# Decode scores from keys turned in 32 x 32 blocks on VectorE and taken in sixteen small TensorE tiles

## Chip, cores and metric

One core of one Trainium2 chip; everything is float32. The metric is the device time of one execution in microseconds, as the median of the runs shown. A run computes the whole step: a prompt of 256 tokens and eight samples of eight tokens each with 2048 cached positions.

## What is computed

One inference step of a single-layer decoder with two mixers in parallel. The change lies in the samples' attention. **MoBA** attends to a sample's own block and to the three past blocks of 256 keys whose mean score is highest; **NSA** combines compressed keys, 16 selected blocks of 64 keys and a window of 512. The past rows come from paged caches.

```python
# MoBA: gate from block means, top 3 blocks, softmax over them and the own block
gate = einsum('bthd,bnhd->bthn', q, kmean)
_, top = lax.top_k(where(arange(nb) < own, gate, NEG_INF), 3)
o_a = gathered_block_attn(q, k, v, concat([top, own]), ok, offset, MOBA_BLOCK, slopes)
# NSA: compressed attention gives importances, which select 16 blocks of 64 keys
ck, cv = compress(k_cmp), compress(v_cmp)            # gelu(flat @ w1 + b1) @ w2 + b2
p_cmp = softmax(q @ ck.T * scale); o_cmp = p_cmp @ cv
imp = einsum('btkgn,nj->btkj', p_cmp, overlap)
o_sel = gathered_block_attn(q, k_sel, v_sel, top_k(imp, 16), ok, offset, SEL_BLOCK, slopes)
```

The scores of all past keys are taken densely and masked afterwards. A cached key row lies with the position on the partition and the head's 64 dimensions along it, while a product on TensorE sums over partitions: keys have to be turned before they can be scored.

## The kernel before

Four blocks run one after another: front (projections), prompt, decode, back (output projection and FFN). The change touches `decode_block` (L1015 on) and a few lines of the other three. Each engine has a program of its own, written by hand, and semaphores tie them together; no scheduler orders anything. `sequence(it, more)` on each engine is one sample: a loop runs it seven times, and `sequence(NB - 1, False)` ends with the eighth, which prepares no next sample. The first sample's gathered pages are prepared ahead of the loop, in a prologue.

PSUM results go through a ring of four banks (`RING`, L966 on). The job lists `FRONT_JOBS`, `NSA_JOBS`, `STEADY` and `LAST` give the order in which the banks are filled, and `BY_DVE` says which are emptied by VectorE, the rest being ScalarE's. `wait_emptied` and `ring` make TensorE wait for a bank's last taker.

In one pass over sample `it` TensorE does this. **Front:** for each quarter of the 2048 MoBA keys 16 transposes of 128x128 (`key_transposes`, L1225), copied out of PSUM into `KTr` by ScalarE and VectorE (`key_copy`), then four products with 512 columns, one for each head pair (`key_scores`, L1242). Between these stand the compressed keys (L1250), the own scores (L1256), the window scores (L1361), and 48 products of the hidden layer of the compressed values (`hidden_values`, through `product`, L1207), split into pieces that fill the gaps. VectorE's `take_keys` (L1684 to L1688) takes each quarter's scores with three operations: sum for the gate, bias, maximum. VectorE then selects (L1724 to L1764), ScalarE takes the exponentials (L1544), and TensorE transposes the probabilities (L1317, L1386). **Mid:** TensorE multiplies the probabilities with the MoBA values (`moba_values`, L1281) and at the same time works on the next sample's gathered NSA pages, four quarters of 1 MB. For each quarter ScalarE copies the compressed part (`relay_quarter`) and the selected values (`keep_quarter`), TensorE transposes the segments (`segment_transposes`, L1182), VectorE and ScalarE take even and odd ones (L1654, L1655), TensorE computes the hidden layer of the compressed keys (`hidden_keys`, 12 products of 128 columns) and transposes the selected keys (`selected_transposes`, L1189). After two quarters `selected_scores` takes a pair's scores (L1201) and `take_selected` adds their bias.

The tile `nsa` has two slots for the four quarters. GpSimd issues the gathers of a sample in order, each once its slot is free:

```python
def slot_free(b, q):
    pool.wait_ge(kept, b * 4 + q + 1)
    pool.wait_ge(relaid, b * 8 + 2 * q + 2)
    pool.wait_ge(filled, nth(b - 1 if b else None, ("sel", q, 0)))
```

The last wait is for the transposes of the slot's selected keys. SyncE loads the MoBA keys by quarters into a tile `Kr` of two slots, as soon as a slot's transposes are done, and the values `Vr` into three slots behind `v_used`.

Of the kernel before, what the change touches and what calls it, by code (L numbers as in the profile page):

```python
# [25 lines left out]
ALU = mybir.AluOpType  # L26
# [81 lines left out]
def front_block(nc, sem, t, d, ps):  # L108
# [28 lines left out]
    with nc.Block() as block:  # L137
# [315 lines left out]
        def _(dve):  # L453
# [51 lines left out]
            for g in range(0, 6, 2):  # L505
                p_out, s_out = kT_dst(g)
                dve.wait_ge(kt_tr, g + 1)
                dve.tensor_copy(p_out, ps[0][:, 0:SEQ]).then_inc(kt_dve, 1)
                dve.tensor_copy(s_out, ps[0][:, SEQ:TOK]).then_inc(kt_dve, 1)
            dve.wait_ge(mod_tr, 1 + N_LATE)  # L510
# [59 lines left out]
def prompt_block(nc, sem, t, d, ps):  # L570

    w1_landed, segs_landed, window_kept = sem("p_w1"), sem("p_segs"), sem("p_window")
# [25 lines left out]
    with nc.Block() as block:  # L598

        @block.sync  # L600
        def _(sp):

            sp.wait_ge(t["rows_stored"], 16 * (6 + 2 + NB))
# [10 lines left out]
            sp.dma_start(d["nsa_win_sample"][:, 0:WIN - T, :], d["cache_nsa_win"][:, T:WIN, :]).then_inc(window_kept, 16)  # L614
            sp.wait_ge(window_kept, 16)
# [348 lines left out]
NSA_JOBS = [job for q in range(4) for job in [("cmp", q, 0), ("cmp", q, 1), ("sel", q, 0)]]  # L964
FRONT_JOBS = ([("key", 0, hp) for hp in range(4)] + [("win", 0, 0)]
              + [("key", q, hp) for q in range(1, 4) for hp in range(4)]  # L966
              + [("psel", 0, 0), ("psel", 1, 0), ("pwin", 0, 0), ("hidden", 1, 1)]
              + [("pmoba", q, 0) for q in range(4)] + [("pown", 0, 0)])
STEADY = FRONT_JOBS + NSA_JOBS[0:3] + [("values", 0, 0)] + NSA_JOBS[3:5] + [("cout", 0, 0)] + NSA_JOBS[5:12] + [("final", 0, 0)]
LAST = FRONT_JOBS + [("values", 0, 0), ("cout", 0, 0), ("final", 0, 0)]  # L970
RING = (0, 1, 4, 5)
BY_DVE = ([("hidden", 1, 1)] + [("key", q, 0) for q in range(3)] + [("values", 0, 0), ("cout", 0, 0), ("pown", 0, 0),
                                               ("final", 0, 0), ("pmoba", 0, 0), ("pmoba", 2, 0)]
          )
N_RING = len(STEADY)
N_SCORE, N_SMALL, N_ACT_CMP, N_OUT, N_EXP, N_MAX = 7, 4, 4, 2, 7, 4
AT_WIN, AT_KEYS = 2, 3
KEPT_SLOTS = 3
DVE_STEPS = 22
# [35 lines left out]
def decode_block(nc, sem, t, d, ps):  # L1015
# [4 lines left out]
    win_landed, zeroed = sem("d_win"), sem("d_zeroed")  # L1020
    filled, scored, small_mm, hidden_mm, keys_mm, out_mm, v_used = (
# [10 lines left out]
    turns = sem("d_turns")  # L1032
    w1 = t["slab"][:, :, :].rearrange("p (w a) (b n) -> p w (a b) n", w=2, n=256)
    Kr, Vr, nsa, relay, vsel, XT, KTr = t["Kr"], t["Vr"], t["nsa"], t["relay"], t["vsel"], t["XT"], t["KTr"]
    Ss, Sw, Sc, PTo, PTs, PTw = t["Ss"], t["Sw"], t["Sc"], t["PTo"], t["PTs"], t["PTw"]
    Sm = XT[:, 0, :, :, :, :].rearrange("p l j v i -> p (l j v i)")[:, 0:PAST + 64]
    PTm = KTr[:, 4:8, :].rearrange("p a (b r) -> p (a b) r", r=P)
    hid, ckT, cv, wkv, qa, qb = t["hid"], t["ckT"], t["cv"], t["wkv"], t["qa_cur"], t["qb_cur"]
    added, mid = t["taps"], t["mid"]
# [33 lines left out]
    def hidden_added(it):  # L1073
        return emptied_dve, it * N_DVE + (PRO_DVE + by_dve(jobs_of(it)).index(("hidden", 1, 1)) + 1)

# [6 lines left out]
    with nc.Block() as block:  # L1082

        @block.sync
        def _(sp):
# [10 lines left out]
            def load_k(it, q):  # L1096
                load_quarter(it, q, Kr, q % 2, 0, k_landed[q % 2])

            def load_v(it, q):
                load_quarter(it, q, Vr, q % KEPT_SLOTS, 512, v_landed[q % KEPT_SLOTS])  # L1100

# [5 lines left out]
            def sequence(it, more):  # L1107
                for q in range(2):
                    sp.wait_ge(filled, nth(it, ("key", q, 3)))
                    load_k(it, q + 2)  # L1110
                if more:
                    for q in range(2):
                        sp.wait_ge(filled, nth(it, ("key", q + 2, 3)))
# [3 lines left out]
                if more:  # L1117
# [5 lines left out]
                else:  # L1123
                    sp.wait_ge(filled, nth(it, ("key", 2, 3)))
# [1446 lines left out]
```

## Time and profile before

| | |
|---|---|
| runs | 1141.04, 1144.10, 1145.11 us |
| median | 1144.1 us |
| span of the profiled execution (its own time) | 1140.6 us |
| one pass of the decode loop | 60.07 us |
| TensorE, VectorE, ScalarE busy in that pass | 58.12, 30.68, 37.57 us |

In the profile PE is TensorE, DVE VectorE, ACT ScalarE, POOL GpSimd and SP SyncE; L1231 is line 1231 of the kernel. A record of a timeline joins like instructions that follow each other, with their count behind the x. A float32 product is two records. Times are microseconds from the start of the span unless marked ns; idle time before an instruction stands in brackets with what ended it.

### The profile page before, as it was taken

What the parts mean: (1) busy time and instruction counts of PE and PEld (TensorE: products, weight loads), DVE (VectorE), ACT (ScalarE), POOL (GpSimd) and SP (SyncE); (2) the same over time, 40 slices, a digit from 0 to 9 for tenths busy, and PEclk for the clock granted to TensorE, in tenths of its full rate; (3) what the DMA queues carried; (4) which work ended last, traced back from release to release, by engine and by line L of the source; (5) the groups of instructions that cost most, each with busy time, mean ns of one, the idle gap of its engine ahead of it and who ended that gap; (6) DMA issues with size and microseconds to landing.
All of it is one profiled execution on the core that took longest, in us unless ns stands there. A gap on an engine that the chain in (4) does not pass through costs nothing. (4 is left out here: it accounts for less than half of the span.)

```text
span 1140.6 us, 25588 instructions
## 1 busy us (share of the span) xinstructions
PE 1051.8 (92%) x9297; PEld 912.2 (80%) x9297; DVE 528.8 (46%) x1174; ACT 544.4 (48%) x1069; POOL 83.0 (7%) x59
## 2 busy tenths in 40 slices
PE   7789996867999999999999999989999799999997
PEld 3578874656777787778787878769998799999997
DVE  1500015524545545463637363657457755555324
ACT  3422214645575666565756564561543444443223
POOL 1143410001000000000000100000000000000000
PEclk9799995867999999999999999988999899999999
DMA  9797776407666575758484846593565154443501
GB/s 331 214 309 246 246 255 224 178 37 279 221 212 231 193 242 179 269 159 284 134 305 132 310 147 221 182 268 103 176 201 166 41 181 147 147 147 148 185 0 47
DMA packets 129909, 219.51 MB, mean 192 GB/s; under 512 B 19348, under 2 KB 74129, under 8 KB 125058
## 3 DMA queue, kind: packets, MB, share of 16 engines
q1 hardware_dynamic: 124962, 185.14, 49.2%
q0 software_dynamic: 4896, 33.68, 8.0%
q8 instruction: 34, 0.56, 0.2%
q14 instruction: 17, 0.14, 0.0%
HBM read 210.46 MB, written 12.45 MB: 195 GB/s over the span
## 5 line engine op out<-in xcount | busy, mean ns | idle before, releaser
L103 PE MATMUL ps<-b_uH,b_slabH 128*128 128x320 f32 x480 | 152.3, 317 | 8.8 <-DVE b_uL L2341 5.3
L104 PE MATMUL ps<-b_uL,b_slabH 128*128 128x320 f32 x480 | 151.7, 316 | 0.0
L105 PE MATMUL ps<-b_uH,b_slabL 128*128 128x320 f32 x480 | 151.0, 315 | 0.0
L1207 PE MATMUL ps<-t_XT,t_slab 128*128 128x128 f32 x1024 | 142.6, 279 | 4.6 <-DVE t_XT L1655 3.5
L2229 DVE TENSOR_TENSOR b_slabL<-t_slab,b_slabH 128x2048 fp32r<-128x2048 f32 (+1 forms) x52 | 109.3, 2124 | 65.2 <-ACT b_slabH L2122 65.2
L1207 PEld LDWEIGHTS ps<-t_XT,t_slab 128*128 128x128 f32 x1024 | 127.2, 193 | 14.8 <-issue 10.6
L2122 ACT ACTIVATE b_slabH<-t_slab 128x2048 fp32r<-128x2048 f32 (+1 forms) x52 | 92.3, 1783 | 96.0 <-PE ps L105 90.6
L103 PEld LDWEIGHTS ps<-b_uH,b_slabH 128*128 128x128 f32 x480 | 93.4, 195 | 10.3 <-issue 6.6
L1504 ACT ACTIVATE t_KTr<-ps 128x512 f32<-128x512 f32 x152 | 82.1, 592 | 23.4 <-PE ps L1231 19.9
L104 PEld LDWEIGHTS ps<-b_uL,b_slabH 128*128 128x128 f32 x480 | 93.3, 194 | 0.0
L105 PEld LDWEIGHTS ps<-b_uH,b_slabL 128*128 128x128 f32 x480 | 93.1, 194 | 0.0
L1207 PE MATMUL ps<-t_XT,t_taps 128*128 128x128 f32 x512 | 83.9, 279 | 0.0
L1231 PEld LDWEIGHTS ps<-t_ident,t_Kr 128*128 128x128 f32 x512 | 55.7, 141 | 20.1 <-issue 13.2
L1207 PEld LDWEIGHTS ps<-t_XT,t_taps 128*128 128x128 f32 x512 | 69.5, 192 | 2.1 <-issue 1.4
L551 POOL DMA_INDIRECT t_nsa<-cache_nsa_kv,t_index x32 | 30.1, 941 | 509.8 <-ACT t_vsel L1504 293.0
L1231 PE MATMUL ps<-t_ident,t_Kr 128*128 128x128 f32 x512 | 62.4, 275 | 0.1
L1654 DVE TENSOR_TENSOR t_XT<-ps,t_XT 128x256 f32<-128x256 f32 x64 | 26.9, 420 | 75.6 <-PE ps L1182 50.5
L1504 ACT ACTIVATE t_relay<-t_nsa 128x512 f32<-128x512 f32 x64 | 36.7, 620 | 38.1 <-DMA t_nsa<-cache_nsa_kv,t_index 37.9
L103 PE MATMUL ps<-b_GH,b_slabH 128*128 (+1 forms) x176 | 54.5, 310 | 0.0
L105 PE MATMUL ps<-b_GH,b_slabL 128*128 (+1 forms) x176 | 54.4, 309 | 0.0
L104 PE MATMUL ps<-b_GL,b_slabH 128*128 (+1 forms) x176 | 54.4, 309 | 0.0
L237 POOL TENSOR_TENSOR t_f_L<-t_slab,t_f_H 128x2048 fp32r<-128x2048 f32 x10 | 46.0, 4600 | 102.1 <-ACT t_f_H L418 102.1
(388 smaller groups left out, 2080.9 us busy)
## 6 DMA issues: line engine op xcount, KB each, us to landing
t_Kr<-cache_moba_kv SPq DMA_DIRECT2D x132, 256.0 KB, 3.0
t_Vr<-cache_moba_kv SPq DMA_DIRECT2D x124, 256.0 KB, 5.7
t_slab<-w_ada SPq DMA_DIRECT2D x22, 1024.0 KB, 7.9
t_slab<-w_gu SPq DMA_DIRECT2D x22, 1024.0 KB, 5.2
t_slab<-w_in SPq DMA_DIRECT2D x17, 1024.0 KB, 6.5
t_slab<-w_down SPq DMA_DIRECT2D x11, 1024.0 KB, 5.0
t_slab<-cmp_w SPq DMA_DIRECT2D x2, 2048.0 KB
t_wkv<-cache_nsa_win SPq DMA_DIRECT2D x8, 512.0 KB, 3.2
```

The costliest lines, as they stand in the source:

```text
L103: pe.matmul(out, w_high, x_high, start=start, stop=False, **kw)
L104: pe.matmul(out, w_high, x_low, start=False, stop=False, **kw)
L105: return pe.matmul(out, w_low, x_high, start=False, stop=stop, **kw)
L237: pool.tensor_tensor(slabL[j % 2][:, :], slab[:, j % 2, :], slabH[j % 2][:, :].bitcast(F32), ALU.subtract).then_inc(w_split, 1)
L551: pool.indirect_dma_start(out=t["nsa"][:, q % 2, :], out_offset=None, in_=d["cache_nsa_kv"], in_offset=bass.IndirectOffsetOnAxis(ap=t["ind ...
L1207: return pe.matmul(out[:, P * j:P * j + P], taps(w, j, lp)[:, P * ht:P * ht + P], XT[:, w, lp, j, :, :].rearrange("p v i -> p (v i)"), sta ...
L1231: last = pe.transpose(bank[:, P * j:P * j + P], Kr[:, 4 * (q % 2) + j, P * hp:P * hp + P], ident[:, :])
L1504: return act.activation(dst, src, ACT.Copy)
L1654: dve.tensor_tensor(XT[:, :, lp, 0, :, :], seg[:, :, :, 0:NSEG:2], odd, ALU.subtract)
L2122: act.activation(slabH[:, s, 0:values], slab[:, s, 0:values], ACT.Copy).then_inc(w_high, 1)
L2229: dve.tensor_tensor(slabL[:, s, 0:values], slab[:, s, 0:values], slabH[:, s, 0:values].bitcast(F32), ALU.subtract).then_inc(w_split, 1)
```

## The change

Nothing is transposed on TensorE for the MoBA keys and the selected keys any more. VectorE turns them where they lie, in square blocks of 32 (`turn_keys`, `turn_selected`): a page of 128 keys by 512 columns is one operation. Afterwards a block of 32 partitions holds 32 of a head's dimensions for 32 keys, and scores are taken with 32 rows at a time, in tiles of 32x32: the row group is the group of keys within the page, the column group the head pair, and four products (four pieces of 32 of a pair's dimensions) add up in one place. The queries are laid out for that by small DMAs through DRAM (`spill_q`, `qsrc`) and padded by ScalarE (`qk`).

```diff
-RING = (0, 1, 4, 5)
+RING = (0, 1, 2, 3)
...
-    def key_scores(it, q):
...
-        for hp in range(4):
-            last = pe.matmul(ps[2 + q % 2][32 * hp:32 * hp + 32, :], qa[:, 32 * hp:32 * hp + 32],
-                             KTr[:, 4 * (q % 2) + hp, :], start=True, stop=True)
...
+    def key_scores(it):
+        banks = [ring(it, ("key", 0, i)) for i in range(4)]
+        pe.wait_ge(q_staged, it * 6 + 6)
+        for n in range(2):
+            pe.wait_ge(keys_turned, it * 16 + (8 * n + 8))
...
+            for r in range(4):
+                for hp in range(4):
+                    for i in range(4):
+                        rows32, c = slice(32 * i, 32 * i + 32), 32 * (4 * hp + r)
+                        last = pe.matmul(banks[i][32 * hp:32 * hp + 32, 256 * n:256 * n + 256]
+                                         .rearrange("p (g s) -> p g s", s=32),
+                                         qk[rows32, r, hp, :], Kr[rows32, 8 * n:8 * n + 8, c:c + 32],
+                                         start=r == 0, stop=r == 3)
+        last.then_inc(filled, 4)
     def selected_scores(it, b, pair):
...
+        pe.wait_ge(sel_turned, b * 4 + (2 * pair + 2))
...
+        for db in range(2):
+            for half in range(2):
+                for kv in range(KV):
+                    r, c = 2 * kv + db, 64 * half + 32 * kv
+                    for i in range(4):
+                        rows32 = slice(32 * i, 32 * i + 32)
+                        last = pe.matmul(ps[RING[(first + i) % 4]][c:c + 32, 0:P].rearrange("p (l s) -> p l s", s=32),
+                                         qsrc[rows32, P + 32 * r:P + 32 * r + 32],
+                                         nsa[rows32, half, :].rearrange("p (l x) -> p l x", l=4)
+                                         [:, :, 256 + 32 * r:256 + 32 * r + 32], start=db == 0, stop=db == 1)
+        last.then_inc(filled, 4)
...
+    def turn_selected(b, q):
+        dve.wait_ge(nsa_landed[q % 2], b * 32 + 16 * (q // 2 + 1))
+        keys = nsa[:, q % 2, :].rearrange("p (l x) -> p l x", l=4)[:, :, 256:384]
+        dve.transpose(keys, keys).then_inc(sel_turned, 1)
...
+    def turn_keys(b, pages):
+        for g in pages:
+            if g % 8 == 0:
+                dve.wait_ge(k_landed[g // 8], b * 128 + 128)
+            dve.transpose(Kr[:, g, :], Kr[:, g, :]).then_inc(keys_turned, 1)
...
     def slot_free(b, q):
...
-        pool.wait_ge(filled, nth(b - 1 if b else None, ("sel", q, 0)))
+        pool.wait_ge(filled, nth(b - 1 if b else None, ("sel", q // 2, 3)))
```

`Kr` grows from 8 to 16 pages, so a whole sample's keys lie there; SyncE reloads all of them once the key scores are done. `take_keys` now takes a bank, which holds 32 keys of every page, and two small reductions join the four partial gates and maxima; `take_selected` takes four pieces of 128 columns. A pair's two slots come free together, when the pair's scores are taken. The order on TensorE and on the others is written anew; the first sample's sixteen pages are turned ahead of the loop. Some semaphores are merged.

On TensorE in the mid of a pass, before, in the piece that begins with segments 0 (`t_relay`) and runs to the first hidden keys (`L1207`); `t_nsa` are the selected keys' transposes, which free a slot:

```order
L1182 MATMUL ps<-t_ident,t_relay 128x128 x4
L1164 REGISTER_ALU
L1180 REGISTER_ALU
L1182 MATMUL ps<-t_ident,t_relay 128x128 x4
L1281 MATMUL ps<-t_Vr,t_KTr 32x128 x16
L1164 REGISTER_ALU
L1187 ISA
L1189 MATMUL ps<-t_ident,t_nsa 128x128 x4
L1164 REGISTER_ALU x4
L1207 MATMUL ps<-t_XT,t_slab 128x128 x2
```

The same place in the changed kernel, from the last of the first hidden keys (`L1233` is the old L1207) through the compressed values (`L1353`) to the pair's scores (`L1225`) and on to the second hidden keys:

```order
L1233 MATMUL ps<-t_XT,t_taps 128x128
L1353 MATMUL ps<-t_w,t_hid 127x64 x4
L1214 REGISTER_ALU x2
L1216 ISA
L1217 ISA
L1225 MATMUL ps<-t_nsa,t_qsrc 32x128 x32
L1184 REGISTER_ALU x3
L1233 MATMUL ps<-t_XT,t_slab 128x128 x2
```

What frees the slots moved from ahead of the first hidden keys to behind them and behind the compressed values.

On VectorE at the start of the mid, before: the own probabilities' copy, the differences of the segments of quarters 0 (banks 4, 5), then the compressed values' copy:

```order
L1783 COPY t_PTo<-ps1 64x128
L1651 ISA
L1488 REGISTER_ALU
L1654 TENSOR_TENSOR t_XT<-ps4,t_XT 128x2x128
L1655 TENSOR_TENSOR t_XT<-ps4,t_XT 128x2x2x63
L1651 REGISTER_ALU
L1488 REGISTER_ALU
L1654 TENSOR_TENSOR t_XT<-ps5,t_XT 128x2x128
L1655 TENSOR_TENSOR t_XT<-ps5,t_XT 128x2x2x63
L1788 REGISTER_ALU
L1789 TENSOR_TENSOR t_cv<-ps1,t_b2 127x128
```

And now, from the same copy (L1803) on; `STREAM_TRANSPOSE` is a turn:

```order
L1803 COPY t_PTo<-ps0 64x128
L1669 ISA
L1671 STREAM_TRANSPOSE t_nsa<-t_nsa 128x4x128 x2
L1648 ISA
L1493 REGISTER_ALU
L1651 TENSOR_TENSOR t_XT<-ps1,t_XT 128x2x128
L1652 TENSOR_TENSOR t_XT<-ps1,t_XT 128x2x2x63
L1648 REGISTER_ALU
L1493 REGISTER_ALU
L1651 TENSOR_TENSOR t_XT<-ps2,t_XT 128x2x128
L1652 TENSOR_TENSOR t_XT<-ps2,t_XT 128x2x2x63
L1676 ISA
```

Turns stand between the segments' differences and ahead of them: two of gathered quarters first, then two pages of keys.

On TensorE in the front, before, from four hidden products through the window scores (L1361) to a quarter's key scores (L1242):

```order
L1207 MATMUL ps<-t_XT,t_slab 128x128 x4
L1207 MATMUL ps<-t_XT,t_taps 128x128 x2
L1360 ISA
L1361 MATMUL ps<-t_KTw,t_qb_cur 64x512
L1363 REGISTER_ALU
L1364 ISA
L1365 MATMUL ps<-t_ckT,t_qb_cur 64x127
L1207 MATMUL ps<-t_XT,t_taps 128x128 x6
L1240 REGISTER_ALU
L1242 MATMUL ps<-t_KTr,t_qa_cur 32x512 x4
```

And now the start of the pass, from the window's transposes (L1372) through all key scores (L1261) to the compressed keys (L1271) and the own scores:

```order
L1372 MATMUL ps<-t_ident,t_wkv 128x128 x4
L1233 MATMUL ps<-t_XT,t_slab 128x128 x8
L1184 REGISTER_ALU
L1253 ISA
L1255 REGISTER_ALU
L1261 MATMUL ps<-t_Kr,t_qk 32x256 x128
L1233 MATMUL ps<-t_XT,t_slab 128x128 x4
L1378 ISA
L1271 MATMUL ps<-t_hid,t_w 64x127 x4
L1277 MATMUL ps<-t_kaT_s,t_qa_cur 32x64 x4
```

All the key scores moved to one place ahead of the compressed keys, the own scores and the window scores.

## Rows read from the trace of the kernel before

**Rows 1.** Page, part 1: busy us (share of the span), instructions.

```profile
span 1140.6 us, 25588 instructions
...
PE 1051.8 (92%) x9297; PEld 912.2 (80%) x9297; DVE 528.8 (46%) x1174; ACT 544.4 (48%) x1069; POOL 83.0 (7%) x59
```

**Rows 2.** Windows: one pass, its front, its mid; last the start of the decode block.

```profile
core 0: us, PE busy (x) PEld busy (x) DVE busy (x) ACT busy (x) POOL busy (x), PEclk, DMA share, GB/s
348.73:408.80 60.07, 58.12 (x664) 47.23 (x662) 30.68 (x90) 37.57 (x89) 3.75 (x4) 1.00 0.65 220
348.73:382.66 33.93, 32.67 (x348) 25.74 (x347) 22.73 (x68) 21.99 (x58) 0.00 (x0) 1.00 0.54 182
382.66:408.80 26.14, 25.45 (x318) 21.49 (x316) 7.95 (x23) 15.58 (x31) 3.75 (x4) 1.00 0.79 268
263.34:271.40 8.06, 6.86 (x31) 6.46 (x32) 4.81 (x11) 5.27 (x11) 1.35 (x2) 0.50 0.77 244
```

**Rows 3.** Groups of instructions on TensorE, whole program: busy us, mean ns | idle before.

```profile
L1231 PE MATMUL ps<-t_ident,t_Kr 128*128 128x128 f32 x512 | 62.4, 275 | 0.1
...
L1242 PE MATMUL ps<-t_KTr,t_qa_cur 128*32 128x512 f32 x256 | 33.5, 604 | 0.0
...
L1189 PE MATMUL ps<-t_ident,t_nsa 128*128 128x128 f32 x128 | 21.3, 291 | 0.0
...
L1201 PE MATMUL ps<-t_KTr,t_qb_cur 128*64 128x512 f32 x64 | 17.3, 617 | 0.8 <-ACT t_KTr L1504 0.8
```

**Rows 4.** Timeline of TensorE: prompt block, start of decode, one pass; columns as headed.

```profile
start us, us, engine line op out<-in xcount [idle before <-releaser]
202.36 2.00 PE L647 MATMUL ps<-t_ksT_p,t_qbT_p 64*128 64x256 f32 x16
...
263.34 1.97 PE L1182 MATMUL ps<-t_ident,t_relay 128*128 128x128 f32 x8 [3.40 <-ACT t_relay L1504]
...
350.53 2.84 PE L1207 MATMUL ps<-t_XT,t_slab 128*128 128x128 f32 x24
...
360.94 1.06 PE L1242 MATMUL ps<-t_KTr,t_qa_cur 128*32 128x512 f32 x8
...
376.75 1.10 PE L1411 MATMUL ps<-t_vsel,t_PTs 128*32 128x64 f32 x64
```

**Rows 5.** Groups of instructions on VectorE.

```profile
L1668 DVE TENSOR_TENSOR t_taps<-t_slab 128x512 f32<-128x512 f32 x8 | 5.2, 682 | 0.1
```

**Rows 6.** Timeline of VectorE in the front of the pass.

```profile
359.30 0.68 DVE L1710 TENSOR_TENSOR t_Sw<-ps,t_c 64x512 f32<-64x512 f32 x1 [2.96 <-PE ps L1361]
...
362.44 0.68 DVE L1684 TENSOR_REDUCE t_gate<-ps 128x2 f32<-128x512 f32 x1
363.04 0.73 DVE L1685 SCALAR_TENSOR_TENSOR t_XT<-ps,t_cm 128x512 f32<-128x512 f32 x1
...
364.41 0.68 DVE L1494 COPY t_KTr<-ps 128x512 f32<-128x512 f32 x1
...
367.37 0.27 DVE L1724 TENSOR_REDUCE t_imp<-ps 128x30 f32<-128x120 f32 x1
...
371.46 0.41 DVE L1661 TENSOR_TENSOR t_hid<-ps,t_mid 128x256 f32<-128x256 f32 x1
```

**Rows 7.** Timeline of ScalarE: prologue, exponentials, relay copies of the pass.

```profile
276.68 1.15 ACT L1504 ACTIVATE t_relay<-t_nsa 128x512 f32<-128x512 f32 x2 [5.86 <-DMA t_nsa<-cache_nsa_kv,t_index]
...
280.01 1.15 ACT L1504 ACTIVATE t_relay<-t_nsa 128x512 f32<-128x512 f32 x2 [0.34 <-DMA t_nsa<-cache_nsa_kv,t_index]
...
377.63 0.35 ACT L1544 ACTIVATE t_XT<-t_XT,t_mmax 128x64 f32<-128x64 f32 x1
...
394.38 1.15 ACT L1504 ACTIVATE t_relay<-t_nsa 128x512 f32<-128x512 f32 x2 [3.87 <-DMA t_nsa<-cache_nsa_kv,t_index]
...
400.71 1.15 ACT L1504 ACTIVATE t_relay<-t_nsa 128x512 f32<-128x512 f32 x2 [1.07 <-DMA t_nsa<-cache_nsa_kv,t_index]
```

**Rows 8.** Timeline of GpSimd: issues of the gathers of two quarters.

```profile
387.14 0.94 POOL L551 DMA_INDIRECT t_nsa<-cache_nsa_kv,t_index  x1 [41.76 <-ACT t_vsel L1504]
392.59 0.94 POOL L551 DMA_INDIRECT t_nsa<-cache_nsa_kv,t_index  x1 [4.52 <-PE ps L1189]
```

More of the change, by code:

```diff
@@ L1183, in segment_transposes @@
                 last.then_inc(filled, 1)
-            def selected_transposes(it, b, q):
-                bank = ring(it, ("sel", q, 0))
-                pe.wait_ge(nsa_landed[q % 2], b * 32 + 16 * (q // 2 + 1))
-                for l in range(4):
-                    last = pe.transpose(bank[:, P * l:P * l + P], nsa[:, q % 2, 512 * l + 256:512 * l + 384], ident[:, :])
-                last.then_inc(filled, 1)
-            def selected_scores(it, b, pair):
-                for half in range(2):
-                    wait_emptied(it, ("sel", 2 * pair + half, 0))
-                if pair == 0:
-                    pe.wait_ge(q_staged, b * 4 + 4)
-                if it is not None or pair:
-                    pe.wait_ge(scores_taken, b * N_SCORE + pair)
-                for half in range(2):
-                    last = pe.matmul(ps[2][64 * half:64 * half + 64, :], qb[:, :], KTr[:, 2 * pair + half, :],
-                                     start=True, stop=True)
-                last.then_inc(scored, 1)
+            def selected_scores(it, b, pair):
+                jobs = NSA_JOBS if it is None else jobs_of(it)
+                first = jobs.index(("sel", pair, 0))
+                last_count = {}
+                for job in jobs[first - 4:first]:
+                    for taken, count in emptied(it, job):
+                        last_count["dve" if taken is emptied_dve else "act"] = (taken, count)
+                for taken, count in last_count.values():
+                    pe.wait_ge(taken, count)
+                if pair == 0:
+                    pe.wait_ge(q_landed, b * 64 + 64)
+                pe.wait_ge(sel_turned, b * 4 + (2 * pair + 2))
+                apart(pe, turns)
+                for db in range(2):
[9 more added lines that the diff above has]
+                last.then_inc(filled, 4)
@@ L1261, in hidden_values @@
             def hidden_values(it, ht, steps, final):
-                out = ps[RING[jobs_of(it).index(("hidden", 1, 1)) % 4]] if ht else ps[6]
+                out = S_WIN if ht else S_OUT
                 for n in steps:
@@ L1265, in hidden_values @@
                 if final:
-                    last.then_inc(filled if ht else hidden_mm, 1)
+                    last.then_inc(hidden_mm, 1)
             def moba_values(it, q):
@@ L1477, in _ @@
             sequence(NB - 1, False)
-        def nsa_copy(eng, copy, it, job):
-            kind, q, i = job
-            bank = ps[RING[(NSA_JOBS if it is None else STEADY).index(job) % 4]]
-            eng.wait_ge(filled, nth(it, job))
-            return copy(KTr[:, q, :], bank[:, :])
         def segments(eng, it, q, i):
@@ L1508, in odd_segments @@
                 seg = segments(act, it, q, i)
+                if it is not None and q and i == 0:
+                    act.wait_ge(v_used, it * 4 + (q + 1))
                 copy(XT[:, :, 2 * q + i, 2, :, :], seg[:, :, :, 1:NSEG:2]).then_inc(emptied_act, 1)
```

354 lines of the change are left out of this document (181 added, 173 removed).

## Prediction

> **What bounds the kernel now.** I read the engines' busy shares first, then the windows of one pass of the decode loop, then the timelines of TensorE, VectorE, ScalarE and GpSimd inside it. The shares say TensorE: 92% busy, VectorE 46% [rows 1]. The change touches the decode block, eight samples that are seven passes of one loop and a last pass, so I price one pass, 60.07 us, and split it where the first segment transposes start, 33.93 us into it [rows 2]: a **front** (scores, selections, probabilities) and a **mid** of 26.14 us (values, and the next sample's gathered pages). TensorE is busy for 32.67 us of the front and 25.45 of the mid.
>
> That is not the whole bound. In the front VectorE is busy 22.73 of 33.93 us [rows 2], and a chain runs through it: window scores, two key steps, importances, top-k, two more key steps, the bias of the exponentials, then ScalarE's exponentials. In the mid the chain is the gather: two slots hold a sample's four quarters in turn, so the third and fourth can be fetched only when the first two have been used. Today's TensorE work covers both chains almost exactly; with less of it they decide.
>
> **What the change takes from TensorE.** The four groups of [rows 3] divided by eight samples: 62.4/8 = 7.8 us of key transposes, 33.5/8 = 4.2 of key scores, (21.3+17.3)/8 = 4.8 for the selected keys, in all 16.8 us a pass. With the transposes go their copies out of PSUM, 17 on ScalarE and three on VectorE. ScalarE's copies I cost at nothing: they stand beside TensorE's work, and the chain of either half waits for VectorE or for the gather.
>
> **What it adds to TensorE.** No row of before is a 32x32 tile, so I bound it. 24 records, twelve products of 128 columns, take 2.84 us [rows 4], 0.24 a product and 1.85 ns a column. Each of the sixteen tiles gets eight key-score products of 256 columns: 8 x 256 x 1.85 ns = **3.8 us if all tiles run side by side**, 15.2 if the four row groups take turns. Column tiles do run side by side: four of 512 columns took 1.06 us [rows 4]. Row halves too: eight products of 256 columns, 3.8 us in turn, took 2.00 [rows 4]. So the low end is near. Between stands the rate at which small products are issued: 64 records in 1.10 us [rows 4], 16 to 17 ns each; 128 products are 256 records, 4.1 us. I take 4.3 with the start, and 1.1 for each selected pair (64 records; 0.5 by columns). That puts 6.5 us in place of 16.8: TensorE's work falls from 58.1 to about 47.8 us a pass.
>
> The Trainium skill, page "TensorEngine Tiling (Array Packing)", section "Instruction Overhead", gives each matmul about 60 cycles; as an estimate that is 25 ns a record and 6.4 us for the key scores. The row with 16 to 17 ns a record disagrees.
>
> **What it adds to VectorE.** Twenty turns of 128x512 elements. No row is a turn; the nearest is an SBUF-to-SBUF step of that shape, 0.68 us [rows 5], and such a step lets the next start 0.60 later (362.44, 363.04 [rows 6]). I take 0.605: 12.1 us, less three copies, which brings VectorE to about 41 of 60: no bound by its sum. The ends: 0.4 if moving is cheaper than adding, 1.2 if the elements pass twice.
>
> **Costed at nothing.** Eight small spills of the scaled queries on SyncE's queue and two VectorE multiplications ahead of the decode block, four query loads a pass ahead of the key loads, two small ScalarE copies that pad the queries, and the merged semaphores. The queries are read a half pass after their loads, and the key loads, now all at once behind the key scores, have until the next mid; should that cover go, the turns start late and the pass grows by what is missing.
>
> **The front after.** At its start stand, at 0.24 us a product and by the present lengths of the rest, 0.45 of window transposes, 1.85 of eight products, key scores 4.3, 0.9 of four products, 0.6 compressed keys, 0.6 own scores: 8.7. The window scores end at 9.8, where VectorE adds their bias (before 359.30, 10.6 into the pass [rows 6]). From there the same chain: 3.14 to the first key step (362.44 [rows 6]), 0.3 more because the compressed score now comes later, two key steps of 1.97 (362.44 to 364.41), importances and top-k to the row maximum 4.09 (367.37 to 371.46 [rows 6]): 21.3. Then a hidden-layer sum 0.33, two key steps 3.95, two small added reductions 0.46, the selection 1.76: 27.8. From the exponentials' start to the end took 377.63 to 382.66, 5.03 [rows 2, 7]: **32.8 us**, 1.1 less than before. TensorE's filling, the second hidden half, runs out at about 17.6, and the selected probabilities come at 22.7: some 5 us idle where it had none. Of the 10.3 us that TensorE saves 7.7 lie in the front, and buy 1.1.
>
> **The mid after.** Before, a slot was free once TensorE had transposed its keys and ScalarE had copied the rest: issues at 387.14 and 392.59, 4.5 and 9.9 us into the mid [rows 8]. After, both wait for the pair's scores, which stand on TensorE behind segments 0 (1.0), two value groups (2.0), segments 1, which wait for ScalarE's second relay copy until 5.3, the first hidden keys (24 records, 2.8 [rows 4]) and the compressed values: 8.9. A VectorE copy empties a bank by 9.3, the scores take 1.1, both gathers issue at 10.5. On GpSimd's queue nothing else waits. The gathers took 7.24 and 8.12 us from issue to the relay copies at 394.38 and 400.71 [rows 7, 8]; I take 7.5, so the third quarter is there at 18.0 instead of 11.7. The fourth follows 3.3 behind, as in the prologue (276.68, 280.01 [rows 7]): 21.3 instead of 18.05. Behind it come relay copy, keep, Om and odd segments (2.2), differences (1.4), three turns (1.8), the final copy (0.2), the second pair's scores (1.25) and the last hidden keys (2.75): 9.6. **30.9 us.** TensorE has work to about 14.6 and then stands some 3.8 us. VectorE's turn of the third quarter waits for the landing too, and all its later work queues behind that.
>
> **The clock.** After 3.40 us of idle TensorE ran at a granted 0.50 for 8.06 us [rows 2, 4], the lower of its two levels (1.2 instead of 2.4 GHz). Two idle stretches of that length now stand in each pass. The cost is the TensorE work on the chain behind them, from nothing to 4 us each; in the front only the last group of probability transposes, 0.6, is on it, and in the mid TensorE has work between the landings. I take 0.6 a pass.
>
> **Sum.** A pass 32.8 + 30.9 = 63.7, +3.6 on 60.07; seven make +25. In the prologue the slots are freed later as well, +3.3, and sixteen turns stand in a row before the first pass, 9.7, less key transposes that the first pass no longer has, 3: +10. The last pass gathers nothing, and TensorE's saving shows: -4. The clock +4. In all **+35 us**: 1140.6 [rows 1] + 35 = 1175.6 against the profiled execution's span. The median of the runs, 1144.1, is 3.5 above that span; with it **1179**. A measurement tells about 0.5%, 5.7 us, from no change.
>
> Low end of the forecast: score products by columns (-0.5 and -1.2), gathers 0.4 sooner, the second 2.8 behind (-0.5), no clock loss: 60.5 a pass, +9 in all, 1153. High end: gathers at 8.1 (+0.6), a clock loss of 4 a pass: 1204.
>
> **Rivals.**
> A **dearer small product** (chance .10): at 25 ns a record key scores take 6.4 and a pair 1.6, +3.1 a pass with both pairs, 7 x 3.1 = 22: 1201. The 16 to 17 ns speak against it, though those products have 64 columns and full-height tiles. The price is the one of the Trainium skill's section named above.
>
> **TensorE stays in charge, the kernel is faster** (.14): gathers land sooner because fewer loads run beside them. It decides at the second landing: 5.4 us after the slots are free instead of 10.8, mid is 10.5+5.4+9.6 = 25.5 and a pass 58.3; with score products by columns 56.6. That is -12 to -24 in the loop and +6 around it: 1126 to 1138. If TensorE's 47.8 and its present 1.95 idle were the pass, it would be 49.8 and the kernel near 1078, but the front's chain of 32.8 stands against that. For the rival: DMA engines are busy 79% of the mid and 54% of the front [rows 2], and the key loads move ahead; against it, the value loads stay.
>
> **Nearly nothing** (.10): the low ends with turns at 0.4: a pass of 59 to 60, 1139 to 1149.
>
> **Row groups take turns, or turns pass twice** (.08): key scores of 15.2 make a pass of 75, near 1260; turns of 1.2 cost 3 a pass behind the second landing and 10 in the prologue, near 1210. The row halves in 2.00 us speak against the first [rows 4]; no row speaks against the second.
>
> **Chances.** Forecast .58, the rivals .10, .14, .10, .08. Faster by over 0.5% .14, within .10, slower .76. The range takes the forecast's 1153 to 1204, the dearer product, the nearly-nothing case down to 1138 and a little of the dear turns: 1138 to 1210. Left out are the faster case and most of the last.
>
> **What would show it.** TensorE idle some 5 us before the selected probabilities' transposes, and 3 to 4 before segments 2, released by ScalarE's relay copy; the two gathers issued 10 us into the mid within 1 us of each other; key scores 4.3 us, a turn 0.6; VectorE above 40 us a pass. I am wrong if the third quarter is there within 14 us of the mid's start, if a pass stays under 59, or if TensorE is never idle in the front.

## The result and the profile after

| | before | after |
|---|---|---|
| runs | 1141.04 to 1145.68 us | 1258.59 to 1260.45 us |
| median | 1144.61 us | 1259.65 us |
| ratio, with its 95% interval | | 1.1011 [1.0990, 1.1032] |
| span of the profiled execution | 1140.6 us | 1258.6 us |

The kernel became slower, as forecast, but by 115 us where 35 were forecast; 1259.65 lies far outside the range of 1138 to 1210. A few executions ran far longer in a slower state (two of e8's twelve, 1433.75 and 2390.47 us), and the times and ratios below leave them out. The page's first and third parts, of the changed kernel (the third: DMA queue, packets, MB, share):

```profile
span 1258.6 us, 29732 instructions
...
PE 1046.2 (83%) x11409; PEld 917.9 (73%) x11409; DVE 623.0 (49%) x1377; ACT 477.0 (38%) x949; POOL 83.0 (7%) x59
...
q8 instruction: 98, 1.61, 0.5%
```

The same queue in the kernel before:

```profile
q8 instruction: 34, 0.56, 0.2%
```

Against [rows 1] ScalarE lost 67 us of work, as the change meant. TensorE's share fell from 92 to 83%, but by the longer span: it was busy only 5.6 us less, where 10.3 a pass, over 70 in the loop, were forecast. The queue that brings the engines their instructions carries nearly three times as much: 64 packets more, 16 KB each, nine for each of the seven passes. The prediction did not look at that queue. The windows of a pass after it, where [rows 2] stand for before: first the mid ahead of it, then the pass, its front and its own mid:

```profile
core 0: us, PE busy (x) PEld busy (x) DVE busy (x) ACT busy (x) POOL busy (x), PEclk, DMA share, GB/s
417.37:449.05 31.68, 25.13 (x422) 21.91 (x420) 21.75 (x50) 12.57 (x24) 3.67 (x4) 0.95 0.61 204
449.05:527.05 78.00, 58.91 (x926) 48.35 (x926) 42.46 (x116) 29.34 (x73) 3.74 (x5) 0.87 0.53 172
449.05:493.85 44.80, 33.13 (x507) 25.83 (x507) 20.72 (x67) 16.62 (x49) 0.08 (x1) 0.85 0.47 154
493.85:527.05 33.20, 25.78 (x422) 22.53 (x420) 21.74 (x50) 12.73 (x24) 3.66 (x4) 0.90 0.62 197
```

The two mids took 31.7 and 33.2 us where 30.9 were forecast, the front 44.8 where 32.8 were forecast. In the mean of the seven passes of 75.8 the mid is 32.9 and the front 42.9: most of the miss is in the front.

TensorE was busy 57.5 us in the mean pass, 58.1 before and 47.8 by the forecast. In 14.9 of these 57.5 its granted clock was 0.50, the lower of its two levels; before, no busy time of the loop lay there. At the full level they would take a half to six tenths of that (108 like records took 6.72 us at a granted 0.52 in e9 and 4.02 at 1.00 in e10), and the pass some 50 to 52: an estimate. So most of the forecast saving is there, and the lower clock hides it.

TensorE's timeline through the first of these mids and the front (columns as in [rows 4]):

```profile
427.14 1.06 PE L1225 MATMUL ps<-t_nsa,t_qsrc 32*32 32x128 f32 x64 [0.76 <-DVE t_cv L1809]
...
435.90 1.68 PE L1202 MATMUL ps<-t_ident,t_relay 128*128 128x128 f32 x8 [3.69 <-ACT t_relay L1504]
...
451.36 0.65 PE L1372 MATMUL ps<-t_ident,t_wkv 128*128 128x128 f32 x4 [2.31 <-issue]
451.85 1.95 PE L1233 MATMUL ps<-t_XT,t_slab 128*128 128x128 f32 x16
457.31 6.55 PE L1261 MATMUL ps<-t_Kr,t_qk 32*32 32x256 f32 x253 [3.51 <-issue]
465.16 0.62 PE L1261 MATMUL ps<-t_Kr,t_qk 32*32 32x256 f32 x3 [1.30 <-issue]
...
468.60 1.91 PE L1382 MATMUL ps<-t_XT,t_qb_cur 128*64 128x512 f32 x2
...
483.23 1.24 PE L1403 MATMUL ps<-t_ident,t_Ss 128*128 128x128 f32 x8 [4.21 <-ACT t_Ss L1554]
```

Three brackets name no releaser: 2.31 us at the pass's first instruction (L1372), 3.51 and 1.30 in the key scores (L1261), together 7.1 us in which TensorE waited for nothing that a semaphore shows. They recur in the loop, as the waits summed over the program (us in total, times, longest) say:

```profile
PE ps L1202 <- ACT t_relay L1504: 50.3, 18, 5.9
PE ps L1403 <- ACT t_Ss L1554: 34.6, 8, 4.4
PE ps L1261 <- issue: 29.1, 14, 4.4
PE ps L1372 <- issue: 12.2, 6, 2.3
```

The first two were forecast: the probabilities' (L1403) by place and size, the relay copy's (L1202) by place, and its sum holds shorter waits of the prologue and ahead of segments 1 as well. The other two were not. VectorE's timeline shows that the key scores did not wait for a turn: the last turns end at 449.84, 7.5 us before the scores start, and VectorE then stands 18.37 us until TensorE's own scores come:

```profile
447.95 1.89 DVE L1677 STREAM_TRANSPOSE t_Kr<-t_Kr 128x512 f32<-128x512 f32 x3
...
469.07 0.17 DVE L1723 TENSOR_TENSOR t_XT<-ps,t_cm 128x8 f32 x1 [18.37 <-PE ps L1280]
...
470.55 0.68 DVE L1729 TENSOR_TENSOR t_Sw<-ps,t_c 64x512 f32<-64x512 f32 x1 [0.60 <-PE ps L1382]
```

What moved meanwhile, by the DMA view of 457 to 467 in 40 slices of 0.25 us:

```profile
GB/s 0 0 0 0 0 0 66 0 0 0 0 0 0 0 0 0 0 0 0 0 0 0 66 0 0 0 0 0 0 0 0 0 0 0 0 0 0 66 0 49
...
q8 instruction: 3, 0.05, 1.7%
```

Until 466.7, after the key scores' end, nothing moved but three instruction packets, at 458.5, 462.5 and 466.3: one every 4 us. So the theory for the experiments, **A**: in before, TensorE's loop body stays where it is executed from; the changed body is too long for that, and each pass fetches it anew. In before no instruction packet moves from 342 to 712 us, through six passes. By the two programs the body went from 1407 instructions to 1923 (a product is two records, and a record a weight load and a product); the traces hold 1434 and 1939 from one branch back to the next, since they count semaphore instructions too. Bodies below are counted by the program. The stretch that asks for instructions fastest, the key scores, cannot be supplied. **B**, the rival: it is the small products themselves that stall, or something they read.

### The profile page after: what moved, and what is told of

It is laid out like the page before. It is cut to its first block and busy times, and to the rows that moved or that the text cites. A ratio compares the mean times of both kernels' runs of the same rounds, so it can differ in the third digit from the quotient of the medians.

```text
span 1258.6 us, 29732 instructions
## 1 busy us (share of the span) xinstructions
PE 1046.2 (83%) x11409; PEld 917.9 (73%) x11409; DVE 623.0 (49%) x1377; ACT 477.0 (38%) x949; POOL 83.0 (7%) x59
## 5 line engine op out<-in xcount | busy, mean ns | idle before, releaser
L1233 PE MATMUL ps<-t_XT,t_slab 128*128 128x128 f32 x1024 | 148.4, 282 | 0.0
L1233 PEld LDWEIGHTS ps<-t_XT,t_slab 128*128 128x128 f32 x1024 | 129.9, 195 | 15.8 <-issue 14.5
L103 PEld LDWEIGHTS ps<-b_uH,b_slabH 128*128 128x128 f32 x480 | 92.0, 192 | 10.3 <-issue 6.6
L1233 PE MATMUL ps<-t_XT,t_taps 128*128 128x128 f32 x512 | 93.3, 300 | 0.0
L1202 PE MATMUL ps<-t_ident,t_relay 128*128 128x128 f32 x256 | 44.4, 327 | 50.3 <-ACT t_relay L1504 50.3
L1261 PE MATMUL ps<-t_Kr,t_qk 32*32 32x256 f32 x2048 | 56.1, 464 | 29.1 <-issue 29.1
L1677 DVE STREAM_TRANSPOSE t_Kr<-t_Kr 128x512 f32<-128x512 f32 x128 | 80.1, 676 | 0.0
L1233 PEld LDWEIGHTS ps<-t_XT,t_taps 128*128 128x128 f32 x512 | 77.6, 211 | 2.7 <-issue 2.7
L1202 PEld LDWEIGHTS ps<-t_ident,t_relay 128*128 128x128 f32 x256 | 34.5, 167 | 59.0 <-ACT t_relay L1504 51.1
L1261 PEld LDWEIGHTS ps<-t_Kr,t_qk 32*32 32x32 f32 x2048 | 39.1, 114 | 43.6 <-issue 37.0
```

The source lines that it names most:

```text
L103: pe.matmul(out, w_high, x_high, start=start, stop=False, **kw)
L1202: last = pe.transpose(bank[:, P * c:P * c + P], relay[:, i, P * c:P * c + P], ident[:, :])
L1233: return pe.matmul(out[:, P * j:P * j + P], taps(w, j, lp)[:, P * ht:P * ht + P], XT[:, w, lp, j, :, :].rearrange("p v i -> p (v i)"), sta ...
L1261: last = pe.matmul(banks[i][32 * hp:32 * hp + 32, 256 * n:256 * n + 256] .rearrange("p (g s) -> p g s", s=32), qk[rows32, r, hp, :], Kr[ro ...
L1677: dve.transpose(Kr[:, g, :], Kr[:, g, :]).then_inc(keys_turned, 1)
```

## Experiments

**e1_wide and e2_unrolled.** e1 halves the instructions of the key scores, 64 products of 512 columns for 128 of 256 (body 1667); e2 keeps them and writes TensorE's seven passes out, so that no branch goes back (a condition that told the loop from the last pass is adapted).

```diff
 e1
-                for n in range(2):
-                    pe.wait_ge(keys_turned, it * 16 + (8 * n + 8))
+                pe.wait_ge(keys_turned, it * 16 + 16)
...
-                                                 qk[rows32, r, hp, :], Kr[rows32, 8 * n:8 * n + 8, c:c + 32],
+                                             qk[rows32, r, hp, :], Kr[rows32, 0:16, c:c + 32],
 e2
-            with pe.Fori(0, NB - 1) as it:
+            for it in range(NB - 1):
```

> The changed kernel with its key scores as 64 products of 512 columns in place of 128 of 256, after one wait for all sixteen turned pages. TensorE's loop body shrinks from 1923 to 1667 instructions (counted in the program: two records with a weight load each per product, one for a transpose). Theory A, the body is fetched anew in every pass (in the changed kernel's pass TensorE stands 2.31, 3.51 and 1.30 us with nothing that the profile names, 7.1 in all, and the instruction queue moves 98 packets where it moved 34): with the shorter body those idle times go, the key scores take 5 to 6 us, a pass 76.4 becomes 64 to 68, the kernel 1180 to 1205, and the instruction queue is back near 34 packets. Theory B, products on 32x32 tiles stall by themselves whatever the program's length: a pass stays above 73, the kernel above 1235, with idle time still ahead of and inside the key scores. Theory C, a wait on VectorE's turns that the profile does not name: as B, and not shorter, since the one wait is for the later page.

> The changed kernel with TensorE's seven passes written out one after the other instead of a loop; the other engines keep their loops, nothing is computed differently. Theory A: instructions come in order, as in the last pass, where the trace shows 0.31 us of such idle time in the key scores instead of 7.1 a pass: a pass 66 to 69, the kernel 1180 to 1210, though the instruction queue now moves more packets than 98. Theories B and C: the same instructions with the same waits, so within 10 us of the changed kernel's 1259.65.

Measured: e1 1246.59 us, ratio 1.0878 [1.0834, 1.0921], 90 instruction packets; e2 1221.90, 1.0670 [1.0640, 1.0700], 82 packets. TensorE's first instruction of a pass and its key scores, e1:

```profile
449.77 0.65 PE L1370 MATMUL ps<-t_ident,t_wkv 128*128 128x128 f32 x4 [1.86 <-issue]
456.26 5.91 PE L1260 MATMUL ps<-t_Kr,t_qk 32*32 32x512 f32 x128 [4.05 <-issue]
```

and e2:

```profile
441.48 0.60 PE L1372 MATMUL ps<-t_ident,t_wkv 128*128 128x128 f32 x4
...
443.79 3.32 PE L1261 MATMUL ps<-t_Kr,t_qk 32*32 32x256 f32 x152
449.77 3.83 PE L1261 MATMUL ps<-t_Kr,t_qk 32*32 32x256 f32 x104 [2.66 <-issue]
```

e1 alone came out as B had it: a pass of 74.2 us in the mean, the kernel above 1235. e2 speaks against B: without the branch back the stall at the pass's start is gone and 38 us with it, at equal products. What is left sits inside the dense key scores. A's numbers for both were too low: 1667 instructions are still fetched anew, and straight code stalls too.

**e3_fill_many and e4_fill_few.** Unused products are added at the end of each pass of the kernel *before*: 160 small ones (body 2047), or 22 of 128 columns (1495).

```diff
+                for n in range(160):
+                    pe.matmul(ps[2][0:64, 0:64], ident[:, 0:64], t["kwT_s"][:, :], start=True, stop=True)
```

> The kernel before with 160 extra products of 64 columns in each pass of TensorE's loop, ahead of the last scores of the selected keys; their result is overwritten. About 5.2 us of work a pass (16 to 17 ns a record, 320 records), and the loop body grows from 1407 to 2047 instructions, above the changed kernel's 1923. Theory A: besides 5.2 us a pass there appears idle time of TensorE without a named cause, 4 to 10 us a pass near the loop's start, the instruction queue moves about 98 packets, and the kernel is at 1205 to 1260. Theory B: no 32x32 tiles, so only the work: 1144 + 36 = about 1181, instruction packets near 34.

> The kernel before with 22 extra products of 128 columns at the same place: the same 5.2 us of work a pass (0.24 us a product) in 88 instructions instead of 640; the body has 1495. All theories: about 1181, no idle time without a named cause, instruction packets near 34. It is the control for the kernel with 160 products: theory A wants 25 to 80 us between the two, theory B less than 8.

Measured, one run each beside a median of 1144.79: e3 1296.23, e4 1179.02. The added products (L1465) and the loop's first line (L1231) of e3, by groups:

```profile
L1231 PE MATMUL ps<-t_ident,t_Kr 128*128 128x128 f32 x512 | 63.2, 277 | 15.9 <-issue 15.9
...
L1465 PE MATMUL ps<-t_kwT_s,t_ident 128*64 128x64 f32 x2240 | 132.1, 222 | 0.0
```

and the instruction queue of e3:

```profile
q8 instruction: 97, 1.59, 0.5%
```

In a kernel with no tile of 32x32 and no turn the long body brings the unnamed idle (15.9 us in six passes, none at this line in [rows 3]) and 63 packets more. Those 15.9 are the fetch; the 132.1 are the added work, dearer than expected: 18.9 us a pass for 320 records, 59 ns each. That is the forecast's 1.85 ns a column, 118 ns for a product of 64 columns: all 160 use the same columns of the engine, while the products of [rows 4] at 16 to 17 ns (L1411) go round four groups of 32 columns, and four such groups ran side by side in the same rows (L1242: four products in 1.06 us). e4 has 34 packets, no unnamed idle at L1231, and costs its 35.5 us of added work. e3 and e4 lie 117 us apart, outside both forecasts (25 to 80, and under 8), and 97 of that is the dearer work. So the packets and the unnamed idle, not the times, tell that a long body alone brings the fetch.

**e11_fill_44** asks where the limit lies: 44 of e4's products, a body of 1583.

> The kernel before with 44 extra products of 128 columns in each pass: twice the work of the 22 of the control, about 10.3 us a pass (0.24 us each), and a loop body of 1583 instructions, between 1495 (34 packets) and 1667 (90 packets). Only work: 1179 + 36 = about 1215 and 34 packets. If the body is already fetched anew: some 85 to 95 packets, idle time without a name of 1.5 to 3 us at the loop's start, 1222 to 1240.

Measured: 1217.84 in one run, beside a median of 1142.68: 75.2 more, a single run, for 69.9 of added work and without idle time at L1231. Its queue and its added products:

```profile
q8 instruction: 35, 0.57, 0.2%
...
L1465 PE MATMUL ps<-t_ident 128*128 128x128 f32 x616 | 69.9, 275 | 0.0
```

So 1583 still fit, and e1's 1667, in another kernel, do not (1611 and 1681 in the traces).

**e5_unrolled_wide** puts e1 and e2 together.

> The changed kernel with both: TensorE's passes written out and the key scores as 64 products of 512 columns. With 512 instructions for the key scores in 5.5 us the written-out kernel still stood 1.1 to 2.9 us a pass in them (1221.9 us); here they are 256 in about the same time. Theory A, instructions come at a limited rate: those idle times fall under 0.5 us, a pass of 68.5 to 71.8 becomes 67 to 68.5, the kernel 1202 to 1214. Rival, the idle time belongs to sixteen tiles working at once and not to the instructions: 1 to 3 us of it stay, 1217 to 1226. The product rate is told beside it: if 512 columns take twice the 21.6 ns of 256, the tiles are bound by columns; if less, by issue.

Measured: 1206.86, 1.0528 [1.0494, 1.0563]. No unnamed idle over 0.4 us is left, and the key scores of e5 take

```profile
509.68 4.46 PE L1260 MATMUL ps<-t_Kr,t_qk 32*32 32x512 f32 x128
```

That is near the forecast's 4.3, but with half as many products. It also sizes the supply. From e2 to e5 the program loses 2048 instructions (8 passes x 128 records x 2) and the queue 8 packets, 82 to 74: 256 instructions a packet. A packet every 4 us is then one record each 31 ns. Records of 256 columns run at 21.8 ns at the full clock (3.32 us for 152 in e2; the 104 behind the stall ran at a granted 0.58), faster than that, and starve; records of 512 columns run at 35 ns (4.46 us for 128) and do not. That this rate is the reason is inferred from these rows, not tried apart: at the end of the changed kernel's pass two packets came 1.5 us apart (446.5 and 448.0), so 4 us is not the shortest spacing. The rival of sixteen tiles that stall by themselves falls, since e5 has the same sixteen tiles and no stall.

The Trainium skill, page "Runtime: NRT & Kernel Launch", section "Instruction fetch mechanics", says that a taken branch to code outside the current window of two 16 KiB pages forces a fetch, and gives blocks of 256 instructions and a store of 2048 for TensorE. The runs agree on the branch and the block. By that window, 512 instructions, before's 1407 would have been fetched anew, and they were not; by the store e1's 1667 and the change's 1923 would have stayed, and they did not. It calls the crossing from block to block mostly hidden; in e2's key scores it was not (14.6 us of unnamed idle in the program).

**e6_early** takes e5 and moves the scores of the first gathered pair ahead of the compressed values in the mid, and the other engines' order with it, so that the slots come free sooner.

```diff
-                compressed_values(it)
                 selected_scores(it, it + 1, 0)
+                compressed_values(it)
```

> As the written-out kernel with 512 columns, but the first pair's selected scores are moved ahead of the compressed values, with ScalarE's second relay copy ahead of its gelu and VectorE's taking of these scores ahead of its copy of the compressed values. Theory of the mid (as predicted: the chain is slots freed, gather, second landing, then 9.6 us): the gathers issue 8 to 9 us into the mid instead of 11.6, the landings come as much earlier, a pass is 2 to 3.3 us shorter, the kernel 14 to 23 us faster than the one without the move. Rival, the landing is not what the mid waits for (VectorE's turns or the value loads are): less than 5 us.

Measured: 1184.25, 1.0326 [1.0285, 1.0366], 22.6 less than e5; a pass of 65.1 us in the mean in place of 68.0, with the third quarter's gather issued 8.4 us into the mid in place of 11.3. This tests the forecast's chain of the mid, which says that the gathers decide there, and bears it out.

**e7_hybrid** undoes half of the change: the selected keys are transposed by TensorE again, as before, and each slot comes free by itself; the MoBA keys stay turned, with e1's products of 512 columns. The body is 1444 instructions and runs as a loop again.

```diff
-                pool.wait_ge(filled, nth(b - 1 if b else None, ("sel", q // 2, 3)))
+                pool.wait_ge(filled, nth(b - 1 if b else None, ("sel", q, 0)))
```

> One part of the change undone: MoBA keys are turned by VectorE and scored in small tiles (64 products of 512 columns), but the selected keys are transposed by TensorE as before, so a gather's slot is free at once, and TensorE's order in the mid is that of before. TensorE's loop stays a loop and has 1444 instructions. Theory A with the predicted chains: instruction packets back near 34, no idle time without a name, the key scores 5.5 to 6, front 34 to 35.5, mid 26 to 27.5, pass 60.5 to 62.5, the kernel 1148 to 1168. Theory B (small tiles stall by themselves): front above 40, the kernel above 1185. If the mid stays above 30, the gather was not what lengthened it.

Measured: 1165.79, 1.0194 [1.0158, 1.0231], with 34 packets. The mid is 27.9 us (458.73 to 486.67; 26 to 27.5 expected), and the pass

```profile
486.67:548.28 61.61, 54.29 (x696) 44.16 (x694) 38.80 (x105) 31.35 (x77) 3.75 (x4) 0.94 0.64 215
```

The gathers of its third and fourth quarters, on GpSimd 4.5 and 10.0 us into that mid, stand where [rows 8] have them:

```profile
463.20 0.94 POOL L555 DMA_INDIRECT t_nsa<-cache_nsa_kv,t_index  x1 [41.51 <-ACT t_vsel L1504]
468.76 0.94 POOL L555 DMA_INDIRECT t_nsa<-cache_nsa_kv,t_index  x1 [4.62 <-PE ps L1202]
```

in place of the changed kernel's, 11.6 and 12.9 into its mid of 417.37:

```profile
429.00 0.94 POOL L555 DMA_INDIRECT t_nsa<-cache_nsa_kv,t_index  x1 [55.72 <-PE ps L1225]
430.25 0.94 POOL L555 DMA_INDIRECT t_nsa<-cache_nsa_kv,t_index  x1 [0.30 <-issue]
```

**e8_hybrid_take and e9_keys_first** shorten what is then left, VectorE's chain in the front and the prologue. In e8 VectorE takes the first bank of key scores before the window's, and half of the first sample's turns stand in the prologue's waits; in e9 it takes two, the key scores start behind 3 products instead of 8, more turns stand in those waits, and the spills behind the loads.

```diff
 e8 (e9 moves the second as well)
+                take_keys(it, 0)
...
-                take_keys(it, 0)
```

> As the kernel with the selected keys as before, and besides VectorE takes the first bank of key scores as soon as they are there, ahead of the own and window scores, and half of the first sample's pages are turned while VectorE waits for gathered pages in the prologue. Theory of the front (VectorE's chain after the window scores sets its length): 1.5 to 2.5 us less a pass, and 3 to 5 us less in the prologue: 14 to 22 us faster than that kernel, 1128 to 1152. Rival, TensorE or the exponentials set the front: only the prologue's gain, under 6 us.

> As the kernel with the selected keys as before and one bank taken early (1149.4 us), with three moves more. First, the key scores stand behind three hidden products instead of eight, and VectorE takes two of their banks ahead of the own and window scores: VectorE's chain sets the front, so 1.2 to 2 us less a pass. Second, the eight query spills go behind the prompt block's weight loads on SyncE's queue (ahead of them they took 3.78 us of it, and the trace of the changed kernel shows TensorE waiting 3.21 us for the last of these loads at 200.90): 3 to 3.6 us less, once. Third, the first sample's pages are turned where VectorE waits in the prologue: 3.5 to 5 less, once. In all 15 to 22 us: 1127 to 1135, below the kernel before. Rival, the front is set by TensorE and the exponentials after all: only the second and third, 1140 to 1143.

Measured: e8 1148.21, 1.0034 [1.0012, 1.0056], still a little slower than before; e9 1142.89, 0.9995 [0.9976, 1.0014], no difference from before that can be measured. e8's gain came as expected. e9's came as its rival had it, 1140 to 1143: its passes of 59.3 to 60.4 are no shorter than e8's 59.0 to 60.1, with the same wait ahead of the probabilities:

```profile
476.66:536.36 59.70, 54.36 (x696) 44.24 (x695) 38.72 (x105) 31.43 (x77) 3.75 (x4) 0.94 0.66 221
...
497.77 1.27 PE L1389 MATMUL ps<-t_ident,t_Ss 128*128 128x128 f32 x8 [2.34 <-ACT t_Ss L1554]
```

Taking the second bank early bought nothing in the loop; what fell is the once-only cost, the first sample's key scores starting at 297.4 instead of 304.5. TensorE is busy 3.8 us less in that pass than in [rows 2], with 6.8 us of its busy time at a granted 0.50, and the pass is 0.4 us shorter.

**e10_warm** adds nine unused products in that wait, to keep TensorE's granted clock up.

> The kernel with the keys first, and nine unused products of 128 columns (2.1 us) on TensorE where it waits for the selected probabilities' exponentials in each pass. If the clock loss behind that wait is on the chain, the granted clock of the loop goes to 1.00 and a pass is 0.3 to 1.5 us shorter, the kernel 2 to 10 us faster; if it is not on the chain, no change within 2 us; if the exponentials come before the nine products end, up to 4 us slower.

Measured: 1146.62, 1.0019 [0.9994, 1.0043]. The mean granted clock rose from 0.920 to 0.935 in the profiled runs and the time did not fall. The 108 records behind the wait's first transposes took 4.02 us at a granted 1.00 (from 558.48) where e9 has 6.72 at 0.52 (from 498.98), and TensorE then stood 1.57 us for ScalarE's next exponentials. So the work at the lower level behind that wait is not on the chain.

## Why the prediction was wrong

**The step that failed** is the front after, "key scores 4.3" among 8.7 us of TensorE's work with nothing idle before it. The sum had no term for the supply of instructions. In the pass shown nearly all of the front's 12 us over the forecast lie ahead of VectorE's window step, 470.55: 21.5 us into the pass, where 9.8 were forecast. 7.1 are unnamed idle; 2.9 are key scores at 6.55 and 0.62 instead of 4.3, of which the first 2.79 us ran at a granted 0.50; the other 1.7 are work behind an idle stretch: the window scores (L1382) took 1.91 at a granted 0.50 (1.2 of 2.4 GHz) where e2's took 1.02. From the window step to the end the front took 23.3 us; the forecast's chain had 23.0. That part was right, and so nearly was the idle time before the probabilities, some 5 us forecast and 4.21 measured.

**The sum, by its terms.** A pass: 63.7 forecast, 75.8 in the mean (first pass from 300.16, last from 830.46). So the loop gave +109 where 25 and the clock's 4 stood. The experiments account for most of it: no branch back -38 (e2), half the instructions in straight code -15 (e5), together 53 of the 80 us missed. The 15 hold e2's 14.6 us of stall and also wider products that are cheaper in themselves (4.46 us for 5.6); no run parts the two. e5, then free of the stall, still has passes of 68.0 in the mean: 34.5 of front, whose 1.7 too much were not taken apart, and 33.6 of mid. There the second landing's relay copy comes at 22.5 where 21.3 was forecast, and what follows takes 11.1 where 9.6 stood. In one of e5's mids:

```profile
561.93 1.94 PE L1202 MATMUL ps<-t_ident,t_relay 128*128 128x128 f32 x8 [5.89 <-ACT t_relay L1502]
...
566.25 1.58 PE L1202 MATMUL ps<-t_ident,t_relay 128*128 128x128 f32 x8
```

From 561.93 to 566.25 TensorE never stood and ran at a granted 0.50 (segments 0 of that mid took 1.04 at the full clock), and segments 3 began 0.8 us after ScalarE's copy was done. So here the clock loss is on the chain. By these rows it is one to two us a pass, an estimate, where the forecast took 0.6; no run takes it away.

The high end of the forecast, 1204, is reckoned from the span, the low end from the median; from the median it is 1208. The range, which ends at 1210, is not touched.

**The mid** was right in mechanism and nearly in size. In the one from 417.37 the gathers were issued 11.6 us in (10.5 forecast) and 1.2 apart, the relay copy came at 17.8 (18.0), segments 2 after 3.69 idle (3.8), 31.7 in all (30.9). That agreement is in part luck: this mid is the shortest of seven, its second landing came at 20.6 where 21.3 stood, and that hides half of what followed, 11.1 for 9.6. That this wait took the place of the selected keys' transposes is what e6 and e7 show: -22.6, and with half the change undone a mid of 27.9. e7 changes the body's form too, so its step from e6 is not the mid's alone.

**The turn** was right: three in 1.89 us, 0.6 to 0.61 apart; it is no bound, VectorE has 42.5 us in the pass shown. The 0.60 was read from a step that reads PSUM, and the turns happen to have the same spacing.

**The small products**: 16 to 17 ns a record was taken from products of 64 columns. The 128-column ones keep it (64 records in 1.06 us), those of 256 columns take 21.8, so 5.6 us for the key scores, not 4.3. The rival of dearer products, with 25 ns, was nearer in price, and is a small part of the result.

**The prologue** came to +11.5 us (first pass from 300.16 instead of 288.67), forecast +10. Of the 11.5, 3.5 arise ahead of the decode block, so the forecast's own part came to 8.0. The spills, costed at nothing, were not free: the prompt's weight loads are queued behind them on SyncE, and TensorE waited for one:

```profile
176.17 3.78 SPq L609 DMA_DIRECT2D spill_q<-t_q_out  x8
...
200.90 2.36 PE L710 MATMUL ps<-t_slab,t_XTp 128*32 128x256 f32 x20 [3.21 <-DMA t_b2v<-cmp_b]
```

and before, at the same product:

```profile
197.42 5.01 PE L702 MATMUL ps<-t_slab,t_XTp 128*32 128x256 f32 x64 [1.64 <-DVE t_XTp L878]
```

So the wait grew by 1.6 us. The six experiments with the spills in that place wait 2.9 to 4.3 us there, and e9 and e10, with the spills behind the loads, 1.64 again. The other 1.9 of the 3.5 arose earlier and were not taken apart.

**The last pass** cost +1.2 us instead of -4, and the back block took 3.8 less than in the profiled run of before; neither was taken apart.

**The rivals.** Faster and nearly nothing did not come. The time is close to the 1260 of "row groups take turns", which is chance: its key scores of 15.2 us are not there; e5 has them in 4.46.

## What to carry to other kernels

Before you replace a few large products by many small ones inside a loop, count the instructions of that engine's loop body, and look at the instruction queue's packets and at idle time without a releaser at the loop's first line: here 1583 stayed and 1667 did not, at 2 to 3 us where the branch goes back and 3 to 5 more where the code is densest. Where two engines' chains already fill a pass, work taken off the busiest engine buys only what those chains leave: in the best version TensorE gave up 3.8 us a pass and the time did not change. And look at the granted clock before you count on such work: here part of what was saved came back at the lower level, behind the idle time that the saving itself had opened.

## What the runs showed of the hardware

- TensorE's loop body was kept from pass to pass with up to 1583 instructions (35 packets for the program) and fetched anew with 1667, 1923 and 2047 (90, 98 and 97 packets); the traces count 1611 and 1681 at the limit. What sets it stays open.
- In the dense key scores, while nothing else moved, instruction packets came 4 us apart, 256 instructions each. In straight code 32x32 tiles with 256 columns (21.8 ns a record) stood 14.6 us in the program without a releaser (e2), with 512 columns (35 ns) they did not (e5).
- Products of 64 columns that all use the same columns of the engine took 59 ns a record (e3), those that go round four groups 16 to 17 ns [rows 4].
- The same 108 records took 4.02 us at a granted 1.00 and 6.72 at 0.52; filling 2.3 us of idle time ahead of them with unused products made the difference (e10, e9), and the pass was no shorter.
- A VectorE turn of 128x512 float32 takes 0.68 us alone and 0.6 in a row, the same as a step that adds two operands [rows 5].
